# Reordering the first units of a fused encoder layer: the key projection ahead of the queries, its operands in three pieces

## The diff under test

The key unit becomes the first of the stream, and the four query units follow it. x comes with its halo in one tensor, in three pieces (a quarter, a quarter and a half of the 1024 rows), each followed by its piece of the key weights. The key unit writes into banks 4 and 5, and its sums of squares into banks 6 and 7. TensorE runs 18 matmuls of ones by ones ahead of the first piece and 4 more ahead of each other piece. The three one-column sums of the tokens are cut into 12 matmuls of 32 columns of weights. In the value unit, the sample's small matmuls move from the end to the beginning. ScalarE and VectorE read the key unit's result after the token roots, ahead of the first query unit's.

```diff
-QUERIES = (0, 1, 3, 4)
-U_K, U_V = 2, 5
+QUERIES = (1, 2, 3, 4)
+U_K, U_V = 0, 5
...
+PIECES = (slice(0, KT // 4), slice(KT // 4, KT // 2), slice(KT // 2, KT))
+HK = KT // 2
...
+            for i, ks in enumerate(PIECES):
+                sp.dma_start(x[:, ks, :], io["x"][:, ks, :]).then_inc(x_in[i], 16)
+                if i == 0:
                     sp.dma_start(small[:, :], io["small"]).then_inc(small_in, 16)
+                cols = slice(ks.start * UW // KT, ks.stop * UW // KT)
+                sp.dma_start(raw[:, 0, cols], io[f"first{i}"]).then_inc(first_in[i], 16)
...
-                if n == 1:
-                    sp.dma_start(x_halo[:, :, :], io["x_halo"]).then_inc(halo_in, 16)
...
                 pe.wait_ge(heads_root, 1)
                 pe.wait_ge(bank_read, BANK_READS[U_V - 2])
+                for k in range(KT):
+                    for j in range(NKV):
+                        rows, cols = slice(32 * j, 32 * j + DEC_T), slice(k * NV + HD * j, k * NV + HD * (j + 1))
+                        pe.matmul(banks[rows, V_BANKS[2], 0:HD], xw[:, k, S0:S0 + DEC_T], raw[:, U_V % RAW, cols],
+                                  start=(k == 0), stop=(k == KT - 1))
                 for g, (c0, rows) in enumerate(((0, HALO), (S0 + OWN0, OWN))):
...
+            def keep_awake(times):
+
+                for _ in range(times):
+                    pe.matmul(banks[:, 7, 0:P], ones[:, :], ones[:, :], start=True, stop=True)
 
             def key_unit():
 
-                load_wait(U_K)
-                pe.wait_ge(bank_read, BANK_READS[U_K - 2])
-                pe.wait_ge(halo_ready, 1)
-                for k in range(KT):
-                    for t in range(2):
-                        mm = pe.matmul(pair(U_K)[:, t, 0:XC], block_of(U_K, 2 * k + t), xw[:, k, :],
-                                       start=(k == 0), stop=(k == KT - 1))
+                pe.wait_ge(consts, 2)
+                keep_awake(18)
+                for i, ks in enumerate(PIECES):
+                    if i:
+                        keep_awake(4)
+                    pe.wait_ge(first_in[i], 16)
+                    for k in range(ks.start, ks.stop):
+                        pe.wait_ge(xw_ready, k + 1)
+                        for t in range(2):
+                            mm = pe.matmul(banks[:, 4 + t, 0:XC], block_of(U_K, 2 * k + t), xw[:, k, :],
+                                           start=(k == 0), stop=(k == KT - 1))
                 mm.then_inc(unit_done, 1)
...
                 for g, tokens in enumerate((x_ss[:, 0:HALO], x_ss[:, S0 + OWN0:XC], x_rep[:, :])):
-                    mm = pe.matmul(banks[:, 6, g:g + 1], tokens, ones[:, 0:1], start=True, stop=True)
+                    for j in range(4):
+                        rows = slice(32 * j, 32 * (j + 1))
+                        mm = pe.matmul(banks[rows, 6, g:g + 1], tokens[:, rows], ones[:, 0:1], start=True, stop=True)
...
-                if half == 2 * U_K + 3:
+                if half == 5:
                     key_sums()
...
(ScalarE)
-                read(n)
-                if n == U_K + 1:
+                if n == 1:
+                    token_roots()
+                    read(U_K)
+                if n != U_K:
+                    read(n)
+                if n == 2:
...
(VectorE, read of the key unit)
-                    dve.tensor_tensor(k_raw[:, :, :], pair(n)[:, :, 0:XC], rms1[:, :].unsqueeze(1).broadcast_to([P, 2, XC]),
+                    dve.tensor_tensor(k_raw[:, :, :], banks[:, 4:6, 0:XC], rms1[:, :].unsqueeze(1).broadcast_to([P, 2, XC]),
                                       ALU.mult).then_inc(bank_read, 1)
...
-                read(n)
-                if n == U_K:
+                if n == 1:
+                    token_inverses()
+                    read(U_K)
+                if n != U_K:
+                    read(n)
+                if n == 1:
                     normalize()
```

More of the change, by code:

```diff
@@ L115 @@
 PARTS = counts(("h", "c", "b", "gc", "ga"))
-HALVES, QUARTERS = 2, 4
-HK, QK = KT // HALVES, KT // QUARTERS
+PIECES = (slice(0, KT // 4), slice(KT // 4, KT // 2), slice(KT // 2, KT))
+HK = KT // 2
 ATT = 6
@@ L170, in build @@
         raw = sb("raw", [P, RAW, UW])
-        [x, x_halo, xw, x_sq], [merged, merged_parts], [hid_parts, hid_s] = overlay(
-            [("x", [P, KT, MC], F32), ("x_halo", [P, KT, HALO], F32), ("xw", [P, KT, XC], F32), ("x_sq", [P, KT, XC], F32)],
+        [x, xw, x_sq], [merged, merged_parts], [hid_parts, hid_s] = overlay(
+            [("x", [P, KT, XC], F32), ("xw", [P, KT, XC], F32), ("x_sq", [P, KT, XC], F32)],
             [("merged", [P, KT, TC], F32), ("merged_parts", [P, KT, 2, OWN], F32R)],
@@ L211, in build @@
         scores = banks[:, 4:6, :].rearrange("p b (h k) -> p (b h) k", k=2 * P)
-        x_in, halo_in = [sem(f"x_in{h}") for h in range(HALVES)], sem("halo_in")
+        x_in = [sem(f"x_in{i}") for i in range(len(PIECES))]
         small_in, cache_in = sem("small_in"), sem("cache_in")
         w_in = [sem(f"w_in{i}") for i in range(RAW)]
-        first_in = [sem(f"first_in{h}") for h in range(QUARTERS)]
+        first_in = [sem(f"first_in{i}") for i in range(len(PIECES))]
         zeroed = sem("zeroed")
         consts, masks, xw_ready, x_tm_in = sem("consts"), sem("masks"), sem("xw_ready"), sem("x_tm_in")
-        halo_ready = sem("halo_ready")
         w_hi, w_lo = sem("w_hi"), sem("w_lo")
@@ L263, in _ @@
         def _(sp):
[L265 to L268, removed]
+            for i, ks in enumerate(PIECES):
+                sp.dma_start(x[:, ks, :], io["x"][:, ks, :]).then_inc(x_in[i], 16)
+                if i == 0:
                     sp.dma_start(small[:, :], io["small"]).then_inc(small_in, 16)
-                for r in range(2 * h, 2 * h + 2):
-                    cols = slice(r * UW // QUARTERS, (r + 1) * UW // QUARTERS)
-                    sp.dma_start(raw[:, 0, cols], io["first"][r]).then_inc(first_in[r], 16)
+                cols = slice(ks.start * UW // KT, ks.stop * UW // KT)
+                sp.dma_start(raw[:, 0, cols], io[f"first{i}"]).then_inc(first_in[i], 16)
             for n in range(1, UNITS):
@@ L366, in v_unit @@
                                        raw[:, U_V % RAW, k * NV:(k + 1) * NV], start=(k == 0), stop=(k == KT - 1))
-                for k in range(KT):
-                    for j in range(NKV):
-                        rows, cols = slice(32 * j, 32 * j + DEC_T), slice(k * NV + HD * j, k * NV + HD * (j + 1))
-                        mm = pe.matmul(banks[rows, V_BANKS[2], 0:HD], xw[:, k, S0:S0 + DEC_T], raw[:, U_V % RAW, cols],
-                                       start=(k == 0), stop=(k == KT - 1))
-                mm.then_inc(unit_done, 1)
[L374 to L379, removed]
-                    for t in range(2):
-                        mm = pe.matmul(pair(0)[:, t, 0:MC], block_of(0, 2 * k + t), xw[:, k, S0:],
-                                       start=(k == 0), stop=(k == KT - 1))
-                mm.then_inc(unit_done, 1)
-            def key_unit():
-                load_wait(U_K)
-                pe.wait_ge(bank_read, BANK_READS[U_K - 2])
-                pe.wait_ge(halo_ready, 1)
-                for k in range(KT):
-                    for t in range(2):
-                        mm = pe.matmul(pair(U_K)[:, t, 0:XC], block_of(U_K, 2 * k + t), xw[:, k, :],
-                                       start=(k == 0), stop=(k == KT - 1))
+                mm.then_inc(unit_done, 1)
+            def keep_awake(times):
+                for _ in range(times):
+                    pe.matmul(banks[:, 7, 0:P], ones[:, :], ones[:, :], start=True, stop=True)
+            def key_unit():
+                pe.wait_ge(consts, 2)
[9 more added lines that the diff above has]
+                                           start=(k == 0), stop=(k == KT - 1))
                 mm.then_inc(unit_done, 1)
@@ L546, in x_sums @@
                 pe.wait_ge(consts, 8)
-                pe.wait_ge(x_ss_step, 6)
+                pe.wait_ge(x_ss_step, 3)
                 pe.matmul(banks[:, 7, 0:XC], ones[:, :], x_ss[:, :], start=True, stop=True).then_inc(ss1_done, 1)
                 for g, tokens in enumerate((x_ss[:, 0:HALO], x_ss[:, S0 + OWN0:XC], x_rep[:, :])):
-                    mm = pe.matmul(banks[:, 6, g:g + 1], tokens, ones[:, 0:1], start=True, stop=True)
+                    for j in range(4):
+                        rows = slice(32 * j, 32 * (j + 1))
+                        mm = pe.matmul(banks[rows, 6, g:g + 1], tokens[:, rows], ones[:, 0:1], start=True, stop=True)
                 mm.then_inc(ss1_done, 1)
@@ L555, in key_sums @@
                 for t in range(2):
-                    mm = pe.matmul(banks[:, 4 + t, 0:XC], blockones[:, :], k_sq[:, t, :], start=True, stop=True)
+                    mm = pe.matmul(banks[:, 6 + t, 0:XC], blockones[:, :], k_sq[:, t, :], start=True, stop=True)
                 mm.then_inc(heads_sum, 1)
@@ L666, in _ @@
                             v_unit()
```

(42 more changed lines are left out.)

## What the kernel has to compute

```python
def mixer_inputs(x, norm_w, w_in, q_norm_w, k_norm_w):
    xn = rms_norm(x, norm_w)
    h, gb, gc, q, k, v, g_conv, g_attn = jnp.split(xn @ w_in, SPLITS, axis=-1)
    q = rms_norm(q.reshape(b, t, N_KV_HEADS, GROUP, HEAD_DIM), q_norm_w)
    k = rms_norm(k.reshape(b, t, N_KV_HEADS, HEAD_DIM), k_norm_w)
```

## Where the time went without the edit

| what | value |
|---|---|
| time, median of 3 executions | 291.1 us (290.42 to 292.46) |
| the profiled execution's own time | 290.15 us |
| its span on the slowest core (core 2) | 288.3 us |
| spans of the eight cores | 286.5 to 288.3 us |
| TensorE busy, matmuls | 277.0 us (96%) |
| VectorE busy | 204.2 us (71%) |
| ScalarE busy | 164.1 us (57%) |
| DMA, mean over the span | 241 GB/s, 69.52 MB |

### One profiled run, no edit

One profiled execution on the slowest core, in us unless ns is written; L12 is line 12 of the kernel. 1 busy time (PEld: TensorE's weight loads), 2 busy tenths in 40 slices (PEclk: granted clock), 3 DMA queues, 4 the chain that ended last, 5 costly groups with the idle time before them and its releaser, 6 DMA issues.

```text
span 288.3 us, 6526 instructions; the slowest of 8 cores (286.5 to 288.3 us)
## 1 busy us (share of the span) xinstructions
PE 277.0 (96%) x2820; PEld 243.0 (84%) x2820; DVE 204.2 (71%) x261; ACT 164.1 (57%) x222; POOL 7.4 (3%) x26
## 2 busy tenths in 40 slices
PE   1899999999999999999999999999999999999996
PEld 1888988998989998989887888878888888788885
DVE  1382298799898988898997947776676665936631
ACT  3030647585938376948886946556666646825320
POOL 4000010000000000001200000000000000000000
PEclk9999997999999999999999999999999999999999
DMA  6999998957566748467357489796979799389711
GB/s 179 318 334 333 347 349 318 301 150 263 188 231 227 260 148 290 149 192 271 124 185 261 140 242 325 252 303 224 289 268 282 259 296 343 136 244 326 208 44 45
DMA packets 12123, 69.52 MB, mean 241 GB/s; under 512 B 1832, under 2 KB 2880, under 8 KB 4160
## 3 DMA queue, kind: packets, MB, share of 16 engines
q1 hardware_dynamic: 12096, 69.12, 73.4%
HBM read 68.15 MB, written 0.97 MB: 240 GB/s over the span
## 4 chain that ended last, share of the span: by engine, by line
PE 93%; DMA 4%; SPq 1%; DVE 1%; issue 0%
PE banks L412 21%; PE banks L459 13%; PE banks L467 12%; PE banks L461 12%; PE banks L460 12%; PE banks L414 8%; DMA x_halo<-in_x_halo 4%; PE banks L404 3%; PE banks L392 3%; PE banks L365 2%; PE banks L634 1%; PE banks L620 1%; PE banks L599 1%; PE banks L445 1%; SPq L272 1%; DVE xw L938 1%
## 5 line engine op out<-in xcount | busy, mean ns | idle before, releaser
L911 DVE TENSOR_TENSOR w_parts<-raw,w_parts 128x2048 fp32r<-128x2048 f32 x57 | 130.3, 2298 | 13.5 <-ACT w_parts L718 13.4
L718 ACT ACTIVATE w_parts<-raw 128x2048 fp32r<-128x2048 f32 x57 | 109.1, 1917 | 50.6 <-DMA raw<-in_w 46.9
L412 PE MATMUL banks<-xn_parts,w_parts 128*128 128x292 f32 x320 | 82.4, 347 | 0.0
L414 PE MATMUL banks<-xn_parts,w_parts 128*128 128x146 f32 x320 | 74.6, 233 | 0.7 <-issue 0.7
L412 PEld LDWEIGHTS banks<-xn_parts,w_parts 128*128 128x128 f32 x320 | 61.3, 192 | 2.3 <-issue 2.1
L414 PEld LDWEIGHTS banks<-xn_parts,w_parts 128*128 128x128 f32 x320 | 62.2, 194 | 0.9 <-issue 0.9
L459 PE MATMUL banks<-w_parts,x_parts 128*128 128x512 f32 x88 | 35.7, 405 | 0.0
L461 PE MATMUL banks<-w_parts,x_parts 128*128 128x512 f32 x88 | 34.4, 391 | 0.0
L460 PE MATMUL banks<-w_parts,x_parts 128*128 128x512 f32 x88 | 34.3, 390 | 0.0
L467 PEld LDWEIGHTS banks<-raw,x_s 128*32 128x32 f32 x704 | 20.6, 110 | 2.2 <-issue 2.2
L467 PE MATMUL banks<-raw,x_s 128*32 128x128 f32 x704 | 22.2, 273 | 0.0
(11 more groups left out here) (174 smaller groups left out, 307.2 us busy)
## 6 DMA issues: line engine op xcount, KB each, us to landing
raw<-in_w SPq DMA_DIRECT2D x62, 1024.0 KB, 8.8
raw<-in_first SPq DMA_DIRECT2D x4, 256.0 KB, 5.4
x_tm<-in_x_tm SPq DMA_DIRECT2D x1, 640.0 KB, 9.7
x<-in_x SPq DMA_DIRECT2D x2, 292.0 KB, 4.2
x_halo<-in_x_halo SPq DMA_DIRECT2D x1, 512.0 KB, 10.6
out_y<-y SPq DMA_DIRECT2D x2, 256.0 KB, 2.8
keys_s<-in_cache_k SPq DMA_DIRECT2D x1, 128.0 KB
cache_v<-in_cache_v SPq DMA_DIRECT2D x1, 128.0 KB
```

The lines of the kernel that those rows point to most:

```text
L412: pe.matmul(out[:, 0:2 * width], block_of(n, i, 0), parts[:, k, :, :].rearrange("p e c -> p (e c)"), start=first, stop=last, skip_group_ch ...
L414: return pe.matmul(out[:, 0:width], block_of(n, i, 1), parts[:, k, 0, :], start=False, stop=last, skip_group_check=True)
L718: act.activation(w_parts[:, m % SLOTS, 0, :], raw[:, n % RAW, :], ACT.Copy).then_inc(w_hi, 1)
L911: dve.tensor_tensor(w_parts[:, m % SLOTS, 1, :], raw[:, n % RAW, :], w_parts[:, m % SLOTS, 0, :].bitcast(F32), ALU.subtract).then_inc(w_lo, 1)
```

## Timing with the edit

Run time went up by 7.5%.

The changed kernel takes 314.08 us (median, 312.68 to 314.53) against 291.09 us of the kernel before: the quotient of the medians is 1.0790, and the ratio on record is 1.0755, with a 95% interval of 1.0685 to 1.0825. The profiled execution took 313.45 us. Its cores do not agree: the spans are either near 288 to 291 us or near 309 to 312 us. This view lists span and mean granted TensorE clock of each core after.

A forecast was written before the change was run, and what follows sets the result against it. TensorE was taken as the bound, busy 277.0 of 288.3 us. From 291.1 us, a second query unit ending 0.8 us later and the clock a wash give about the forecast 291.7 us, between 289.2 and 293.4.

The forecast's parts named there:

- a second query unit that ends 0.8 us later: Opening: this unit, waiting for the key's bank read, ends near 27.8 us instead of near 27.0.
- the clock a wash: Slowest core: recovering about 1.7 us behind small bursts against as much lost at the new standstill; half of each taken.
- The wait: Opening, ahead of the second query unit: TensorE stands still some 2.7 us until the key's bank read, now the first.
- The term for the clock behind the small bursts: Slowest core before: clock granted at 0.83 behind small bursts, about 1.7 us lost; the new standstill may cost as much.
- The way to the other side: Opening and clock: standstill hidden and clock holding gain 1.9 + 1.0 us, giving 288.2 us; faster by over 1%: 0.13.

## Review

### Why the prediction was wrong

The forecast was 291.7 us, no change within 1%; the kernel took 314.08 us. Its own terms add up to 291.9 us (291.1 us, a second query unit that ends 0.8 us later, and the clock a wash); the 0.2 us do not matter here.

**The wait was seen and sized about right.** The forecast said that the second query unit would stand still for some 2.7 us, because the count of bank reads that it waits for now has the key's read as its first; the trace shows 3.03 us. It put the end of that unit at 27.8 us; on core 4, which lost no clock, it is 28.6 us (24.38 + 4.21). The key unit was put at 15.4 us and ended at 16.6; the sums of the tokens, estimated at 1.4 us, took 0.9. These errors are within a microsecond or so, and that core's span was 287.6 us, against 286.5 to 288.3 us of the eight cores before.

**The step that failed is the clock.** The forecast said that the standstill "may cost as much again on some core", meaning the 1.7 us lost behind the small bursts of matmuls in the kernel before (a clock of 0.83 over 10 us), and called the sum a wash. The main cause of the measured slowdown is the wait: with it in the kernel, the granted clock is held at 0.81 for about 160 us on two to six cores in every execution, and one held pair sets the time. With the wait taken away, and all else of the change left in, the kernel took 291.97 us, and no core was below 0.988 in ten executions; with the matmuls of ones taken away and the wait left in, it took 313.28 us; with both taken away, 291.29 us. Counted by executions of the changed order on that chip, pairs were held down in all 23 with the wait and in one of 20 without it (328.98 us). So the term that the forecast put at 1.7 us on some core, and at nothing on balance, measured some 23 us. The sum closes, by estimate: 13% fewer matmuls over 160 us are some 20 us, the unit behind the standstill at the lower level 1.7 us more (5.88 against 4.21), together 22 of the 22.9 us between a held core (310.5 us) and the free one (287.6 us).

**The term for the clock behind the small bursts was no safe guide.** The forecast took the largest loss in the trace before as the bound for a new pause. That trace had pauses of 1.2 and 0.7 us on its slowest core and no hold. Nothing in it priced a pause of 3 us.

**The way to the other side was also too rosy.** It said that a hidden standstill and a steady clock would give 288.2 us. With the standstill removed the kernel took 291.97 us, no faster than before. The 1.4 to 2.5 us by which TensorE was early were given back as 1.02 us ahead of the value unit, where the read of the third query unit stands behind ScalarE's wait for weights, and 1.36 us ahead of the sums of the queries, behind GpSimd's copy. Nor was the clock steady: five of the eight cores of that profile are at 0.993 or 0.994. But a core at 1.000 also took 287.5 us, no less than the cores before.

**What is not shown** is how the wait does it. That TensorE stands still and its clock falls for that reason does not fit every core: on the slowest pair of the profiled execution the clock was at 0.81 from about 13 us, some 11 us ahead of that pair's own wait (24.0 to 27.0 us on core 6), while two other pairs fell some 9 and 12 us after theirs, and a fourth never did. Whether the early fall was chance, or came from other cores or from the execution before, was not tried. The wait takes 3 us of TensorE and also moves all later work by 3 us; a kernel that filled the pause with work gave no answer, since the two chips that it ran on hold the kernel before itself down to 310 us. On one of these the changed kernel is slower by 0.95% alone (0.63 to 1.28%), which is within the forecast's 1%, but at a clock of 0.90 to 0.92 that the forecast did not have in mind; the 7.55% belongs to runs in which the kernel before has the full clock.

### What to carry to other kernels

When units are put in another order, look at every wait that counts reads in that order: here a unit waited for a read of banks that it never touches, and the fix is one number, though it only brings the kernel back to the time before. A pause that TensorE did not have before is not priced by its length: here 3 us of wait went with 23 us of time. Where a trace shows full clock on all cores, compare the granted clock of each core after the change before looking at anything else, and look up on each core whether the clock fell before or behind the pause that is blamed. And a unit that started earlier gained nothing here, because the engines that read its result were not put in the same order.

### What the runs showed of the hardware that was not expected

The granted clock has a third value beside its two levels: 0.81, held for about 160 us on the first chip, from about 13, 34 or 37 us on, and then given back with TensorE as busy as before. It comes by pairs of cores: in all 17 executions of the changed kernel the two cores of a pair were held together, while in many of them the other pair of the same die stayed at 0.988 to 1.000. The Trainium skill, on the page "TensorE: Matmul & The Clock Gate", Part 1, section "Seeing it yourself", tells of a peak-current limit of 13/16 that takes a whole die once three of its cores run dense matmuls, and holds it while the load lasts. The level agrees with the 0.81 here. The rest does not: cores 4 and 5 kept 1.000 and 0.988 while 6 and 7 of their die were at 0.899, and the kernel before keeps TensorE busy for 96% of the span with 1.00 on seven cores and 0.994 on the eighth. The measurement decides.

A pause of the same length does not cost each core the same. Behind waits of 3.03 and 3.04 us, core 4 ran the next unit in 4.21 us, core 0 in 5.88 us and core 5 in 7.07 us, the last two in part at the lower level (0.50 in the profile).

Chips differ: the same kernel before took 291.31 us on one chip, 310.12 and 309.78 us on two others, where its granted clock fell to 0.90 to 0.94 by itself.

Matmuls of ones in the opening made the kernel before faster by 0.64% (0.4 to 0.88%). Its profile then shows 1.000 on all eight cores; why the later dip of single cores to 0.994 went away was not tried.
